# Stick-breaking attention: the softplus tile split in a high and a low part, its sums as f32r matmuls, and a new order of TensorE's work per head pair

### What does this kernel compute?

```python
z = jnp.einsum('bqhd,bkhd->bhqk', q, k) * scale
causal = k_pos < q_pos
log_beta = jax.nn.log_sigmoid(z)
log_1m = jnp.where(causal, log_beta - z, 0.0)            # -softplus(z)
later = lax.cumsum(log_1m, axis=3, reverse=True) - log_1m
w = jnp.where(causal, jnp.exp(log_beta + later), 0.0)
out = jnp.einsum('bhqk,bkhd->bqhd', w, v)
```

### What was edited?

The softplus tile is copied to an f32r tile `sb_hi` by ScalarE, and VectorE subtracts that copy to leave an f32r tile `sb_lo` (in the place of `sb_r`). The triangular and the ones matrix get f32r copies once, ahead of stage v2. Both sums run on the high and the low part, f32r, in place of one f32 matmul each. TensorE's step is now: sums of n-2, mask of n, scores of n, values of n-3.

```diff
+        sb_lo = place("sb_lo", [P, 3, 2, 384], F32R, at=big + 16384)
+        sb_hi = place("sb_hi", [P, 2, 2, 384], F32R, at=sq_at)
...
-            def sb_scores(p):
+            def sb_mask(p):
...
                 for a in range(2):
                     pe.matmul(bank_pair[p % 3][:, a, 0:384], ident_r[:, :], mask_r[:, :], start=True, stop=False,
                               skip_group_check=True)
+
+            def sb_scores(p):
+
...
             def sb_sums(p):
-                pe.wait_ge(sb_d2, p + 1)
+                pe.wait_ge(sb_rl, p + 1)
+                parts = (sb_hi[:, p % 2], sb_lo[:, p % 3])
                 for a in range(2):
-                    pe.matmul(bank_pair[p % 3][:, a, 0:384], C("ntri"), sb_r[:, p % 3, a, :], start=False, stop=False,
-                              skip_group_check=True)
+                    for r in parts:
+                        pe.matmul(bank_pair[p % 3][:, a, 0:384], ntri_r[:, :], r[:, a, :], start=False, stop=False,
+                                  skip_group_check=True)
                 for a in range(2):
-                    mm = pe.matmul(bank_pair[p % 3][:, a, P:SEQ], C("nones"), sb_r[:, p % 3, a, SEQ:384], start=False, stop=True,
-                                   skip_group_check=True)
+                    for n, r in enumerate(parts):
+                        mm = pe.matmul(bank_pair[p % 3][:, a, P:SEQ], nones_r[:, :], r[:, a, SEQ:384], start=False, stop=(n == 1),
+                                       skip_group_check=True)
                 mm.then_inc(sb_c, 1)
...
                     sb_sums(n - 2)
+                if n < KT:
+                    sb_mask(n)
+                    sb_scores(n)
                 if 0 <= n - 3 < KT:
                     sb_values(n - 3)
-                if n < KT:
-                    sb_scores(n)
...
+            A(ntri_r[:, :], C("ntri"), ACT.Copy)
+            A(nones_r[:, :], C("nones"), ACT.Copy)
...
                     A(sb_w[:, p % 2], bank_pair[p % 3][:, :, 0:384], ACT.Exp).then_inc(sb_a2, 1)
+                p = n - 1
+                if 0 <= p < KT:
+                    act.wait_ge(sb_d2, p + 1)
+                    if p >= 2:
+                        act.wait_ge(sb_c, p - 1)
+                    A(sb_hi[:, p % 2], sb_r[:, p % 3], ACT.Copy).then_inc(sb_rh, 1)
...
                     STT(sb_n[:, p % 2], sb_r[:, p % 3], -2.0, scores, ALU.mult, ALU.add).then_inc(sb_d1, 1)
+                p = n - 1
+                if 0 <= p < KT:
+                    dve.wait_ge(sb_rh, p + 1)
+                    TT(sb_lo[:, p % 3], sb_r[:, p % 3], sb_hi[:, p % 2].bitcast(F32), ALU.subtract).then_inc(sb_rl, 1)
```

More of the change, by code:

```diff
@@ L236, in program @@
         ident_r = place("ident_r", [P, P], F32R, at=big + 42496)
+        ntri_r = place("ntri_r", [P, P], F32R, at=big + 45056)
+        nones_r = place("nones_r", [P, P], F32R, at=big + 45568)
+        sb_lo = place("sb_lo", [P, 3, 2, 384], F32R, at=big + 16384)
+        sb_hi = place("sb_hi", [P, 2, 2, 384], F32R, at=sq_at)
         f_hi = place("f_hi", [P, FT, SEQ], F32R, at=big)
@@ L352, in program @@
         bias_in = [sem(f"bias_in{i}") for i in range(4)]
+        sb_rh, sb_rl = sem("sb_softplus_hi"), sem("sb_softplus_lo")
         rope_in, rope_d = [sem(f"rope_turned{n}") for n in range(3)], sem("rope_done")
```

### What does the profiler show before the change?

One profiled execution on the slowest core, in us unless ns is written; L12 is line 12 of the kernel. 1 busy time (PEld: TensorE's weight loads), 2 busy tenths in 40 slices (PEclk: granted clock), 3 DMA queues, 4 the chain that ended last, 5 costly groups with the idle time before them and its releaser, 6 DMA issues.

```text
span 1701.3 us, 32990 instructions
## 1 busy us (share of the span) xinstructions
PE 1627.4 (96%) x12018; PEld 1437.5 (84%) x12018; DVE 1307.7 (77%) x2229; ACT 870.7 (51%) x1505; POOL 104.3 (6%) x174
## 2 busy tenths in 40 slices
PE   6999999999999999889999999799999999899999
PEld 4778766788888888675799999789999999699999
DVE  5899887788768877678677787777887686578874
ACT  4664485344113333556565554255555586555552
POOL 0001120000000023120001212000000000000000
PEclk9999999999999999999999999999999999999999
DMA  9246651345567855340256668635455644055554
GB/s 369 90 138 225 223 143 59 116 161 186 198 198 240 267 169 169 108 141 2 75 193 205 218 197 293 268 107 177 174 185 179 204 153 158 13 171 182 179 197 137
DMA packets 80829, 292.04 MB, mean 172 GB/s; under 512 B 10432, under 2 KB 12224, under 8 KB 78928
## 3 DMA queue, kind: packets, MB, share of 16 engines
q1 hardware_dynamic: 69552, 249.03, 42.8%
q0 software_dynamic: 11168, 41.54, 7.6%
HBM read 270.54 MB, written 18.68 MB: 170 GB/s over the span
## 4 chain that ended last, share of the span: by engine, by line
PE 72%; DVE 18%; issue 4%; ACT 3%; DMA 2%; ACTq 0%; DVEq 0%; SPq 0%; POOLq 0%
PE bank L745 22%; PE bank L746 21%; PE bank L747 21%; DVE stat L2159 2%; DVE w_lo L1614 2%; DVE prob L2178 1%; DVE bank L1626 1%; DVE ada_raw L1627 1%; DVE qk L1809 1%; DMA raw<-weights 1%; PE bank L833 1%; DMA ada_raw<-ada_w 1%; PE bank L957 1%; PE bank L942 1%; DVE tmp L1808 1%
## 5 line engine op out<-in xcount | busy, mean ns | idle before, releaser
L745 PE MATMUL bank<-u_hi,w_hi 128*128 128x256 f32 (+1 forms) x1936 | 612.9, 317 | 15.0 <-DVE u_lo L1989 3.9
L746 PE MATMUL bank<-u_lo,w_hi 128*128 128x256 f32 (+1 forms) x1936 | 597.8, 309 | 0.0
L747 PE MATMUL bank<-u_hi,w_lo 128*128 128x256 f32 (+1 forms) x1936 | 597.7, 309 | 0.0
L1614 DVE TENSOR_TENSOR w_lo<-raw,w_hi 128x1024 fp32r<-128x1024 f32 x372 | 452.0, 1222 | 147.4 <-ACT w_hi L1182 135.0
L1182 ACT ACTIVATE w_hi<-raw 128x1024 fp32r<-128x1024 f32 x360 | 375.5, 1050 | 175.6 <-PE bank L747 147.3
L745 PEld LDWEIGHTS bank<-u_hi,w_hi 128*128 128x128 f32 x1936 | 369.7, 191 | 43.3 <-issue 14.6
L746 PEld LDWEIGHTS bank<-u_lo,w_hi 128*128 128x128 f32 x1936 | 369.9, 191 | 22.0 <-issue 3.8
L747 PEld LDWEIGHTS bank<-u_hi,w_lo 128*128 128x128 f32 x1936 | 369.8, 191 | 18.5
L745 PE MATMUL bank<-hid_hi,w_hi 128*128 128x512 f32 (+1 forms) x512 | 174.1, 340 | 0.0
L747 PE MATMUL bank<-hid_hi,w_lo 128*128 128x512 f32 (+1 forms) x512 | 172.1, 336 | 0.0
L746 PE MATMUL bank<-hid_lo,w_hi 128*128 128x512 f32 (+1 forms) x512 | 172.1, 336 | 0.0
(11 more groups left out here) (319 smaller groups left out, 2310.5 us busy)
## 6 DMA issues: line engine op xcount, KB each, us to landing
raw<-weights SPq DMA_DIRECT2D x372, 512.0 KB, 3.3
ada_raw<-ada_w SPq DMA_DIRECT2D x80, 512.0 KB, 4.3
ada_first<-ada_w SPq DMA_DIRECT2D x16, 512.0 KB, 14.1
bias_sb<-bias_na POOLq DMA_DIRECT2D x16, 256.0 KB, 3.1
toep_dram<-zeros POOLq DMA_DIRECT2D x8, 512.0 KB, 9.0
bat_dram<-bat POOLq DMA_DIRECT2D x16, 256.0 KB, 4.2
ca_dram<-ca POOLq DMA_DIRECT2D x16, 256.0 KB, 3.3
s_bat<-bat_dram POOLq DMA_DIRECT2D x4, 1024.0 KB, 9.6
```

Source lines behind the costliest of these rows:

```text
L745: pe.matmul(dst, wh, hi[:, kt, xs], start=first, stop=False)
L746: pe.matmul(dst, wh, lo[:, kt, xs], start=False, stop=False)
L747: return pe.matmul(dst, wl, hi[:, kt, xs], start=False, stop=final)
L1614: TT(w_lo[:, slot, :], raw[:, slot, :], w_hi[:, slot, :].bitcast(F32), ALU.subtract).then_inc(S["lo"], 1)
```

### How fast was the old version?

| what | value |
|---|---|
| time, median of 3 runs | 1701.44 us |
| the profiled execution: its own time, its span | 1703.41 us, 1701.3 us |
| TensorE busy, whole span | 1627.4 us (96%) |
| one pair in the steady part, from one L2308 to the next (1462.25 to 1467.00) | 4.75 us |
| 1460 to 1465 us: TensorE, VectorE, ScalarE busy | 4.53, 3.17, 3.00 of 5.00 us |
| the last L2309 starts; first matmul of wo2 (L745) starts | 1472.74 us; 1481.57 us |
| 1460 to 1465 us: granted clock | 1.00 |

### Faster or slower?

Change in run time: +0.74%.

| | before | after |
|---|---|---|
| time, median | 1701.82 us (4 runs) | 1715.37 us (4 runs) |
| ratio to before, 95% interval | | 1.0074 (1.0062 to 1.0087) |
| the profiled execution: its own time, its span | 1703.41 us, 1701.3 us | 1714.64 us, 1712.5 us |
| the stage: first maximum (L2308; after L2328) to first matmul of wo2 | 1438.73 to 1481.57: 42.84 us | 1434.96 to 1492.91: 57.95 us |
| second to last pair, from maximum to maximum on the chain of waits (1443.51 to 1471.74; 1439.74 to 1480.98) | 28.23 us | 41.24 us |

Slower, by 0.74%, above the predicted range of 1704 to 1711 us. The stage alone grew by 15.1 us. The profiled execution of before reached it 3.8 us later than that of after, so its span differs by only 11.2 us.

A forecast was written before the change was run, and what follows sets the result against it. The prediction took a new 5.4 us loop through the low part, against 4.75 us per pair, as the bound. Six passes added 4.2 us and the end 1.0, about 5.2 together: 1706.7 us; it predicted 1707.0 us, range 1704.0 to 1711.0.

The forecast's parts named there:

- The direction: Whole kernel: slower by over 0.2% with chance 0.83, within 0.2% with 0.14, faster with 0.03.
- the new loop: Per pair: low part 0.99, sums 1.15, mask 0.40, scores 0.93, two operations 1.95; 5.4 us against 4.75.
- the clock: TensorE would idle some 2 us in each pair; a lower granted clock would add to this, no size given.
- The sums: Triangular and ones sums: four triangular and four narrow f32r matmuls take about 1.15 us, against about 2.0 us in f32.
- this risk: Narrow f32r matmuls no faster than f32 passes of two: sums cost 0.3 to 0.6 us more per pair, up to 1711 us.
- the step from pair to pair: Second pair to last: the new loop, passed six times, adds 6 x 0.7 = 4.2 us.
- The end: Last pair: copy and low part add 0.8 + 1.0 us, shorter sums give back 0.9; 1.0 us more.
- The claim that the values fit in behind the scores: TensorE's values, taken out of the second loop, fit in behind the new one; no cost given.
- The way to "not slower": Sums and mask together in 0.8 us or less: the 4.75 us VectorE and ScalarE loop sets the pace, 1702.3 us.
- the predicted growth of 5.2 us: Whole kernel: 4.2 us from six passes of the loop and 1.0 us at the end, giving 1706.7 us.

### Why was the prediction wrong?

The main cause of the outcome is a wait that the split put in TensorE's way: the sums must wait for the low part, which VectorE makes only behind the two operations of the next pair. The wait costs twice. It lengthens the loop per pair from 4.75 to 5.53 us, and it leaves TensorE idle between its bursts, 3.02 us ahead of the first sums, so that its granted clock falls to the lower level for most of the stage, where the period is up to 7.65 us. With dummy matmuls in the gaps the clock stayed at 1.00 and the kernel took 1706.07 us instead of 1715.37; with the wait taken away, by sums that read the high part twice and leave the low part out, it took 1702.24 us. The kernel before took 1701.82 us beside the change and 1700.03 us beside these two.

Point by point:

- **The direction and the new loop were right.** The prediction traced a loop from the low part over sums, mask and scores to the next pair's two operations and back, and gave it 5.4 us. At full clock it took 5.53 us in the changed kernel and 5.54 us in the one with the gaps filled.
- **The step that failed is the clock.** The prediction saw that TensorE would idle about 2 us in each pair, said that a lower clock "would add to this", and gave it no term in the sum and no room in the range. That idle time came out as 1.43 to 2.12 us in the pairs with values to do, but the first two pairs' sums, which had none, waited 3.02 and 2.92 us. The lower clock cost 8.8 us of the 15.1 us by which the stage grew, more than everything that was summed. At the low level the TensorE part of the loop took 4.76 us instead of 2.65, and all of it lay on the chain. The fall came after the first of these waits, to which the kernel before had no counterpart: there the first sums started 0.29 us after the dummy matmuls. The Trainium skill, page "TensorE: Matmul & The Clock Gate", section "HAM oscillation — how this bites in real kernels", describes bursts of matmuls that alternate with waits for DMA, where each burst starts at the low clock. This case agrees with it in part: between waits the granted clock was 0.50 from 1443.5 to 1453.0 us and 0.57 from 1456 to 1472 us, but not every burst started low. The first sums behind the 3.02 us still started at full speed, 0.18 us apart from 1442.80 to 1443.16 us, and the fall came within that burst; from 1472 to 1474 us the clock was 1.00 again.
- **The sums were mis-sized.** Eight f32r matmuls per pair were put at 1.15 us; they took 0.97 + 0.40 = 1.37 us at full clock. The row that this was taken from, 0.55 us for two f32r mask matmuls, gives about 1.5 us for four of them and four a third as wide, so the 1.15 us does not follow from it; nor did the mask's 0.40 us in the sum follow from its row of 0.55, though 0.40 is what it then took. The four narrow matmuls, 128 columns each, start 0.11 us apart (only the first and second 0.06), where a third of the spacing of the wide ones, 0.17 to 0.18 us, would be 0.06. The prediction named this risk and put it outside the sum. That its loop came within 0.11 us is partly luck: the low part took 0.92 us instead of 0.99 and the scores 0.89 instead of 0.93, which hid half of the error in the sums. With a pace before of 4.70 us on average (28.23 us over six pairs) instead of 4.75, the step from pair to pair grew by 0.82 us and not 0.7, 4.91 us over six pairs and not 4.2.
- **The end was somewhat too small.** 1.0 us was predicted for the last pair's copy and low part less the shorter sums; with the clock held up it was 1.39 us. The way from the last addition to its sums became 2.02 us longer (0.05 to 2.07 us) instead of 1.8, as ScalarE's copy of the last pair stands behind its exp of the pair before and waited about 0.2 us for it; and the shorter sums gave back 0.64 us (from their start to exp 1.40 us instead of 2.04), not 0.9.
- **The claim that the values fit in behind the scores was right.** With only that order put into the kernel before, it took 1699.99 us against 1700.03, ratio 1.0002 (0.9993 to 1.0012).
- **The way to "not slower" did not come about.** For that the prediction asked for sums and mask in 0.8 us together; at full clock they took 1.37 + 0.40 = 1.77 us.

Without the clock's cost the predicted growth of 5.2 us would have stood against 6.3 us of stage time, and the 1706.07 us measured with the gaps filled lies inside the range that was given, 1704 to 1711 us.

### What carries over to other kernels?

A shorter operation on one engine is worth nothing if its new operand is made, in the fixed order of another engine, behind work of the next step: write down the whole loop with each engine's order, and look where the new operand stands. If that loop leaves TensorE waiting for a large part of a step, price the matmuls of the loop at the lower clock as well, from rows at that level, and let the range reach that far; dummy matmuls in the gaps tell the two costs apart. The low clock hardly matters where TensorE isn't on the chain: the kernel whose sums read the high part twice, and so did not wait for the low part, had a clock of 0.85 between 1440 and 1476 us and lost at most 0.17%. How long a single wait lasts does not tell alone whether the clock falls: the kernel before kept 1.00 with a wait of 1.49 us ahead of its second pair's sums, while the one that read the high part twice showed 0.69 from 1440 to 1444 us, where its longest wait was 1.17 us. What made the difference was not tested.

### What did the runs show of the hardware that was not expected?

The narrow f32r matmuls of this kernel gained far less over f32 than the wide ones. Between 1472 and 1474 us of the changed kernel the clock was at full speed, and the timeline shows the starts:

```profile
1472.45 0.34 PE L1140 MATMUL bank<-sb_lo,ntri_r 128*128 128x384 f32 x1
1472.63 0.33 PE L1140 MATMUL bank<-sb_hi,ntri_r 128*128 128x384 f32 x1
1472.80 0.34 PE L1140 MATMUL bank<-sb_lo,ntri_r 128*128 128x384 f32 x1
1472.97 0.22 PE L1144 MATMUL bank<-sb_hi,nones_r 128*128 128x128 f32 x1
1473.03 0.27 PE L1144 MATMUL bank<-sb_lo,nones_r 128*128 128x128 f32 x1
1473.14 0.28 PE L1144 MATMUL bank<-sb_hi,nones_r 128*128 128x128 f32 x1
1473.25 0.28 PE L1144 MATMUL bank<-sb_lo,nones_r 128*128 128x128 f32 x1
```

Those of 384 columns start 0.17 to 0.18 us apart. Those of 128 columns start 0.11 us apart, not a third of it, except that the second follows the first after 0.06 us. Before, the f32 form showed two records per matmul. Its four records of 384 columns took 1.56 us on the chain, against 0.97 us for the four f32r matmuls in their place; its four records of 128 columns took 0.46 us, against 0.40 us. So the split saved 0.6 us on the wide sums and next to nothing on the narrow ones, though in both four records stand in the place of four. At the low clock the narrow ones start 0.21 us apart (1451.11, 1451.32, 1451.53), so this spacing goes with TensorE's clock. Each matmul has a weight load of its own, and the loads of the narrow ones start as far apart as the matmuls, 0.11 us at full clock (1472.97, 1473.08, 1473.19); so the loads may set the pace, which was not tested.
